# A hybrid decoder trunk on one core: the two halves of attention in the other order, and one weight split made in four pieces

## The chip, the core and the metric

The program runs on one core of a Trainium2 chip. The core has TensorE (PE, with its weight loads shown apart as PEld), VectorE (DVE), ScalarE (ACT), GpSimd (POOL), SyncE (SP, which only issues DMA here), and 16 DMA engines. The metric is device time in microseconds (us), the median of several executions; one further execution was recorded by the hardware profiler.

## What is computed

One sequence of 256 tokens, model width 1024, float32, two layers. Layer 0 is a gated linear recurrence (HGRN2) with a dense SwiGLU. Layer 1 is sparse attention with a top-2-of-8 expert SwiGLU. The change touches only the attention of layer 1:

```python
def block(i):                     # 128 queries: i = 0, 1
    lc = einsum(qi, k_cmp) + bias           # 15 compressed keys
    pc = masked_softmax(lc, dist_c >= 0);   o_cmp = einsum(pc, v_cmp)
    ls = einsum(qi, ks) + bias              # selected keys: here all causal ones
    ps = masked_softmax(ls, ...);           o_slc = einsum(ps, vs)
    lw = einsum(qi, kw) + bias_w            # window of 512: here all causal ones
    pw = masked_softmax(lw, ...);           o_win = einsum(pw, vw)
    return gq[..., 0:1] * o_cmp + gq[..., 1:2] * o_slc + gq[..., 2:3] * o_win
h = h + concat(heads) @ w_out               # "mixB": 1024 x 1024
```

There are 16 heads of width 64. Queries 0 to 127 see 128 keys, queries 128 to 255 see 256 keys. The two blocks are independent of each other until the output projection, which needs all heads of both.

## The kernel before

**Units.** Attention is worked off in 32 units, one for each block of 128 queries (`tt`) and head (`h`). The list `units` is made from `ORDER`, which is `(1, 0)` before: units 0 to 15 are the queries with 256 keys (called wide here, score tiles of 2 x 256 for the two branches), units 16 to 31 those with 128 keys (narrow, 2 x 128).

**One unit** goes through the engines like this. PE multiplies queries by keys for both branches into a PSUM bank `L` (three banks in rotation, two units per step). DVE adds the bias into an SBUF slot of `LB` (L1501), takes the row maxima (L1504), and two steps on makes the weight from the sum of the exponentials (L1573, L1574). ACT takes the exponentials (L1144, once per branch). The weights are multiplied in by POOL (L796); of even wide units the first branch is scaled by ACT instead (L1160). PE transposes the probabilities (L1965) into one of two `PT` banks. ACT copies them to SBUF (L1167 for one wide unit, L1171 for a pair of narrow ones). PE multiplies them by the values into an `OT` bank, eight heads to a bank, and ACT copies a full bank out (L909).

**The order on each engine is written out.** All four engines run a loop over `s`. PE, for even `s`: scores of units `s` and `s+1`, transposes of `s-4` and `s-3`, values of `s-6` and `s-5`. ACT: exponentials of `s`, the scaled copy of `s-1`, the copy of the transposed `s-4`. DVE: bias and maxima of `s`, weights of `s-1`. The compressed branch of a block (16 small products, a softmax on DVE and ACT, two transposes at L1952) stands at `s = 4` for the first block and `s = 12` for the second, and PE waits for its softmax ahead of the transposes of the next step. An engine that waits holds everything behind it in its list.

**The output projection** (`mixB`, four pieces of 256 columns) is made of three products of split float32 numbers: weight and input are each held as a high part (ACT rounds it, L519) and a low part (DVE subtracts it, L525). The weights lie in a ring of six slots and the splits in three pairs of buffers, so the splits of pieces 0, 1 and 2 can be made before or during attention. That of piece 2 is made inside the loop: the high part on ACT at `s = 6` (`refill(make_hi, act, ("qB", 3))`), the low part on DVE at `s = 9`. The rounding of the attention output (L953) and its low part (L1271) follow the last heads.

**After attention** come the projection, routing and eight passes over the expert weights (items), each 48 chunks of 896 KB that go through twelve buffers in the order in which PE uses them. SP fetches the first four chunks as the ring slots of the last weights come free; chunk 3 waits for the low part of `mixB` piece 2.

Of the kernel before, what the change touches and what calls it, by code (L numbers as in the profile page):

```python
# [25 lines left out]
F32 = mybir.dt.float32  # L26
# [3 lines left out]
ALU = mybir.AluOpType  # L30
ACT = mybir.ActivationFunctionType
# [6 lines left out]
TT = T // P  # L38
# [11 lines left out]
FK = FFN // P  # L50

HB, G, HP, DH = 16, 4, 4, 64
ORDER = tuple(reversed(range(TT)))
CMP, STRIDE, HID = 32, 16, 256
NCMP = T // STRIDE - 1
ROWS_C = HB // 2 * NCMP
# [27 lines left out]
PER_ITEM = len(ITEM)  # L84
LAG = 4
KEPT = 6
assert PER_ITEM % DEEP == 0
EPS = 1e-6
HTOK = (4, 5, 0, 1)
# [184 lines left out]
def trunk(nc, ins, out):  # L274
# [5 lines left out]
    with ctx:  # L280
# [7 lines left out]
        ring = sb("ring", [P, RING, SLOT])  # L288
# [205 lines left out]
        def halves_used(eng, name):  # L494

            if name[0] == "dn" and name[1] < FFN // 256 - 1:
                eng.wait_ge(half_used, name[1] + 1)
            elif name[0] == "dn":
                filled(eng, ("down", 3))
            else:  # L500
                filled(eng, name)
# [3 lines left out]
        def raw_arrived(eng, name):  # L505
            s, k = RAW[name]
            eng.wait_ge(slot_ready[s], 16 * (k + 1))
            return ring[:, s, :]
# [12 lines left out]
        def make_lo(eng, name):  # L521

            m, k = PAIR[name]
            eng.wait_ge(hi_ready[m], k + 1)
            eng.tensor_tensor(w_lo[:, m, :], ring[:, RAW[name][0], :], w_hi[:, m, :].bitcast(F32), ALU.subtract).then_inc(lo_ready[m], 1)  # L525

        def refill(make, eng, name):

            n = SPLIT.index(name) + PAIRS
            if n < len(SPLIT):  # L530
                make(eng, SPLIT[n])
# [57 lines left out]
        def pv_release(eng, u):  # L589

            if u % 8 == 7:
                filled(eng, ("OT", u // 8))
            else:
                eng.wait_ge(pv_done, u - u // 8 + 1)
# [318 lines left out]
        def _(act):  # L913
# [224 lines left out]
            for s in range(len(units) + LAG):  # L1138
                if s < len(units):
                    w = P * (units[s][0] + 1)  # L1140
                    act.wait_ge(row_max, s + 1)
                    for br in range(2):
                        v = LB[:, s % KEPT, br, 0:w]
                        act.activation(v, v, ACT.Exp, bias=RM[:, s, br:br + 1], accum_out=RS[:, s, br:br + 1]).then_inc(exp_done, 1)  # L1144
                if s == 0:
                    k = filled(act, ("kcsum",))
                    act.activation(kcsq, ps[:, k, 0:G * NCMP], ACT.Ln, bias=eps[:, :], scale=1.0 / DH).then_inc(bank_free[k], 1)
                    evacuated(act, ("kcsum",))
                    act.activation(kcsq, kcsq, ACT.Exp, scale=-0.5).then_inc(rs_b, 1)
                if s == 6:  # L1150
                    refill(make_hi, act, ("qB", 3))
                if s in CMP_AT:
                    tt = CMP_AT.index(s)
                    act.wait_ge(pc_shift, ORDER.index(tt) + 1)
                    act.activation(PC[:, tt, :, :], PC[:, tt, :, :], ACT.Exp).then_inc(pc_exp, 1)
                if 1 <= s <= len(units) and not both_on_pool(s - 1):
                    u = s - 1
                    act.wait_ge(weight_ready, u + 1)
                    v = LB[:, u % KEPT, 0, 0:P * (units[u][0] + 1)]
                    act.activation(v, v, ACT.Copy, scale=RW[:, u, 0:1]).then_inc(p_ready, 1)  # L1160
                if s >= LAG:
                    u = s - LAG
                    if units[u][0]:
                        k = filled(act, ("PT", u))
                        if u >= 4:
                            pv_release(act, u - 4)
                        act.activation(PTB[:, u % 4, :], ps[:, k, :], ACT.Copy).then_inc(bank_free[k], 1)  # L1167
                    elif u % 2 == 1:
                        k = filled(act, ("PT", u - 1))
                        pv_release(act, u - 4)  # L1170
                        act.activation(PTB[:, u % 4 - 1:u % 4 + 1, 0:T], ps[:, k, :].rearrange("p (u n) -> p u n", u=2), ACT.Copy).then_inc(bank_free[k], 1)  # L1171
                    if u % 8 == 7 and u > 8:
                        heads_out(act, u // 8 - 1)
# [61 lines left out]
        def _(dve):  # L1235
# [303 lines left out]
            for s in range(len(units) + 1):  # L1539
                if s - 3 in CMP_AT:  # L1540
                    tt = CMP_AT.index(s - 3)
                    k = filled(dve, ("PCT", tt))
                    dve.tensor_copy(PCT[:, tt, :, :], ps[0:ROWS_C, k, 0:T].rearrange("p (a t) -> p a t", a=2)).then_inc(bank_free[k], 1)
                if s == 1:
                    dve.wait_ge(rs_b, 7)
                    evacuated(dve, ("kc",))
                    dve.wait_ge(keys_zero, 1)
                    for par in range(2):
                        half = slice(DH * par, DH * par + DH)
                        last = dve.scalar_tensor_tensor(KCZ[half, :, par, :], KCT[half].rearrange("p (g n) -> p g n", g=G), cols[half, ROW_K:ROW_K + 1],  # L1550
                                                        kcsq[half].rearrange("p (g n) -> p g n", g=G), ALU.mult, ALU.mult)
                    last.then_inc(norm_b, 1)
                if s == 4:
                    k = filled(dve, ("vc",))
                    wide = [ROWS_C, HB // 2, DH]
                    for a in range(2):
                        last = dve.tensor_tensor(VCZ[:, 4 * a:4 * a + 4, :].rearrange("p j (r d) -> p (j r) d", r=2),
                                                 ps[0:ROWS_C, k, DH * a:DH * a + DH].unsqueeze(1).to_broadcast(wide),
                                                 K("own")[0:ROWS_C].unsqueeze(2).to_broadcast(wide), ALU.mult)
                    last.then_inc(bank_free[k], 1)  # L1560
                if s == 9:
                    refill(make_lo, dve, ("qB", 3))
                if 2 < s < len(units):
                    biased(s)
                if s in CMP_AT:
                    cmp_scores(CMP_AT.index(s))
                if s - 1 in CMP_AT:
                    cmp_weights(CMP_AT.index(s - 1))
                if s >= 1:
                    u = s - 1  # L1570
                    tt, h = units[u]
                    dve.wait_ge(exp_done, 2 * u + 2)
                    link(dve.reciprocal(RW[:, u, :], RS[:, u, :]))  # L1573
                    dve.tensor_tensor(RW[:, u, :], RW[:, u, :], gates[:, tt, 3 * h + 1:3 * h + 3], ALU.mult).then_inc(weight_ready, 1)  # L1574
# [591 lines left out]
```

## Time and profile before

| what | value |
| --- | --- |
| median of 3 runs | 1432.58 us (1430.47 to 1433.01) |
| the profiled execution, its own time | 1433.25 us |
| its span (first to last instruction) | 1431.6 us |
| mean granted TensorE clock | 0.979 |
| PE busy | 1379.3 us (96%) |
| DVE, ACT, POOL busy | 428.4, 307.9, 149.3 us |
| DMA | 452.08 MB, mean 316 GB/s |

The span is split by what the program does: attention's loop lies between 427 and 500 us, the output projection and routing up to 539 us, and the expert passes fill the rest. Busy time of an engine says how much it had to do in a stretch; the idle time in front of an instruction, with the engine that ended it, says who was late.

### The profile page before, as it was taken

The numbers are of one execution on the slowest core, as the hardware profiler recorded it, in microseconds if no ns is written. First come the engines' busy times: TensorE is split into PE (matmuls) and PEld (weight loads), VectorE is DVE, ScalarE is ACT, GpSimd is POOL, SyncE is SP. The second block draws the span as 40 slices with busy tenths as digits, with TensorE's granted clock in tenths as the row PEclk, the third lists the DMA queues.
The fourth block names the chain that finished last, engine by engine and source line by source line (L and its number), as shares of the span: only waits on it lengthen the run. The fifth ranks groups of instructions, "written<-read, shape, count | busy, mean of one in ns | idle before, by whom it ended". The sixth has DMA issues, their size and how long they took to land.

```text
span 1431.6 us, 36077 instructions
## 1 busy us (share of the span) xinstructions
PE 1379.3 (96%) x16146; PEld 826.2 (58%) x16146; DVE 428.4 (30%) x614; ACT 307.9 (22%) x497; POOL 149.3 (10%) x223
## 2 busy tenths in 40 slices
PE   7999999999998899999999999999999999999995
PEld 7999999998985593343343343343343343344343
DVE  5986565556458730110110110110110110110120
ACT  5735534434457821000000000000000000000000
POOL 0500100000304714001001001001001001001001
PEclk9999999999997989999999999999999999999997
DMA  8853365555957057999999999999999999999993
GB/s 270 265 178 119 122 214 190 184 177 162 203 170 267 1 207 301 402 418 401 418 418 398 419 418 402 419 418 402 419 418 401 419 418 402 418 418 395 418 398 144
DMA packets 132305, 452.08 MB, mean 316 GB/s; under 512 B 12563, under 2 KB 74236, under 8 KB 132162
## 3 DMA queue, kind: packets, MB, share of 16 engines
q1 hardware_dynamic: 126386, 435.11, 78.5%
q0 software_dynamic: 5600, 14.62, 4.1%
q8 instruction: 127, 2.08, 0.6%
q10 hardware_dynamic: 176, 0.14, 0.0%
q14 instruction: 16, 0.13, 0.0%
HBM read 436.46 MB, written 11.80 MB: 313 GB/s over the span
## 4 chain that ended last, share of the span: by engine, by line
PE 87%; DMA 6%; DVE 3%; ACT 2%; issue 1%; POOL 0%; SPq 0%; POOLq 0%; ACTq 0%; DVEq 0%
PE ps L1661 87%; DMA more<-in_moe_w_gu 4%; DMA ring<-in_moe_w_down 2%; DVE arena L1501 1%; DMA ring<-in_a_w_in 1%; DVE arena L1504 1%; ACT x_hi L934 1%; DMA arena<-item_rows,arena 0%; PE ps L1965 0%; POOL arena L796 0%; DVE w_lo L525 0%; ACT arena L1144 0%; SPq L687 0%; PE ps L1773 0%; ACT between L1171 0%
## 5 line engine op out<-in xcount | busy, mean ns | idle before, releaser
L1661 PE MATMUL ps<-more,arena 128*32 128x448 f32 x3456 | 330.0, 539 | 4.1 <-DMA more<-in_moe_w_gu 4.0
L1661 PE MATMUL ps<-ring,arena 128*32 128x448 f32 (+1 forms) x2752 | 266.0, 539 | 1.2 <-ACT arena L1213 1.2
L1630 DVE TENSOR_TENSOR arena<-arena,ps 128x448 f32<-128x448 f32 x48 | 29.8, 621 | 769.4 <-PE ps L1661 765.2
L1661 PEld LDWEIGHTS ps<-more,arena 128*32 128x32 f32 x3456 | 105.1, 110 | 224.9 <-issue 214.3
L1661 PE MATMUL ps<-ring,between 128*32 128x256 f32 x3360 | 189.4, 379 | 0.6 <-DMA ring<-in_moe_w_down 0.6
L1661 PEld LDWEIGHTS ps<-ring,arena 128*32 128x32 f32 (+1 forms) x2752 | 86.5, 111 | 171.7 <-issue 161.2
L525 DVE TENSOR_TENSOR w_lo<-ring,w_hi 128x2048 fp32r<-128x2048 f32 x67 | 153.6, 2295 | 78.1 <-ACT w_hi L519 78.0
L1661 PEld LDWEIGHTS ps<-ring,between 128*32 128x32 f32 x3360 | 105.3, 110 | 86.8 <-issue 8.2
L519 ACT ACTIVATE w_hi<-ring 128x2048 fp32r<-128x2048 f32 x67 | 127.6, 1910 | 97.3 <-PE ps L1661 89.6
L1661 PE MATMUL ps<-more,between 128*32 128x256 f32 x2016 | 115.3, 379 | 0.0
L1224 ACT ACTIVATE arena<-ps 128x448 f32<-128x448 f32 x48 | 26.1, 544 | 414.0 <-PE ps L1661 414.0
L1661 PE MATMUL ps<-x_hi,w_hi 128*128 128x256 f32 x672 | 96.8, 295 | 7.6 <-ACT x_hi L934 5.0
L1231 ACT ACTIVATE arena<-ps 128x512 f32<-128x512 f32 (+1 forms) x16 | 7.0, 488 | 428.0 <-PE ps L1661 428.0
L885 POOL DMA_DIRECT2D item_rows<-arena x32 | 17.6, 549 | 756.1 <-ACT arena L1231 753.2
L1661 PEld LDWEIGHTS ps<-x_hi,w_hi 128*128 128x128 f32 x672 | 88.1, 199 | 12.9 <-issue 7.2
L1661 PEld LDWEIGHTS ps<-more,between 128*32 128x32 f32 x2016 | 64.3, 110 | 44.8
L1661 PE MATMUL ps<-x_lo,w_hi 128*128 128x256 f32 x672 | 88.4, 285 | 0.0
L1661 PE MATMUL ps<-x_hi,w_lo 128*128 128x256 f32 x672 | 87.5, 283 | 0.0
L1661 PEld LDWEIGHTS ps<-x_lo,w_hi 128*128 128x128 f32 x672 | 84.8, 194 | 0.0
L1661 PEld LDWEIGHTS ps<-x_hi,w_lo 128*128 128x128 f32 x672 | 83.7, 192 | 0.0
L1661 PE MATMUL ps<-hid,w_hi 128*128 128x256 f32 x352 | 63.8, 283 | 0.0
L1661 PEld LDWEIGHTS ps<-hid,w_hi 128*128 128x128 f32 x352 | 54.9, 192 | 0.0
(271 smaller groups left out, 1111.8 us busy)
## 6 DMA issues: line engine op xcount, KB each, us to landing
more<-in_moe_w_gu SPq DMA_DIRECT2D x144, 896.0 KB, 19.9
ring<-in_moe_w_gu SPq DMA_DIRECT2D x112, 896.0 KB, 19.6
ring<-in_moe_w_down SPq DMA_DIRECT2D x80, 896.0 KB, 20.1
more<-in_moe_w_down SPq DMA_DIRECT2D x48, 896.0 KB, 20.1
ring<-in_ffn_w_gu SPq DMA_DIRECT2D x22, 1024.0 KB, 5.1
ring<-in_a_w_in SPq DMA_DIRECT2D x16, 1024.0 KB, 11.7
ring<-in_ffn_w_down SPq DMA_DIRECT2D x11, 1024.0 KB, 4.9
ring<-in_w_kv SPq DMA_DIRECT2D x6, 1024.0 KB, 5.0
```

Source lines behind the costliest of these rows:

```text
L519: eng.activation(w_hi[:, m, :], src, ACT.Copy).then_inc(hi_ready[m], 1)
L525: eng.tensor_tensor(w_lo[:, m, :], ring[:, RAW[name][0], :], w_hi[:, m, :].bitcast(F32), ALU.subtract).then_inc(lo_ready[m], 1)
L885: pool.dma_start(rows_i[:, :, PIECE * n:PIECE * n + PIECE].rearrange("o (a t) d -> t (o a) d", t=32), yt[32 * n:32 * n + 32, :, :]).then_i ...
L934: last = act.activation(x_hi[:, T * c:T * c + T], hT[:, c, :], ACT.Copy, scale=cols[:, gain + c:gain + c + 1])
L1224: act.activation(SU[:, a, :], ps[:, b, 0:QUARTER], ACT.Silu).then_inc(bank_free[b], 1)
L1231: act.activation(yt[:, groups, :], ps[:, b, 0:PIECE * (2 - n)].rearrange("p (a d) -> p a d", d=PIECE), ACT.Copy).then_inc(bank_free[b], 1)
L1501: dve.tensor_tensor(lb, ps[:, k, 0:2 * w].rearrange("p (b t) -> p b t", b=2), BD[:, h:h + 1, T - w:T].to_broadcast([P, 2, w]), ALU.add).th ...
L1504: dve.reduce_max(RM[:, s, :], lb, AX.X, negate=True).then_inc(row_max, 1)
L1630: dve.tensor_tensor(SU[:, a, :], SU[:, a, :], ps[:, b, 0:QUARTER], ALU.mult).then_inc(bank_free[b], 1)
L1661: return pe.matmul(o, w, x, start=start, stop=stop, **kw)
```

## The change

`ORDER` is turned round: units 0 to 15 are now the narrow ones (queries with 128 keys), units 16 to 31 the wide ones. Everything that is derived from `ORDER` follows: which units share a `PT` bank, which are scaled by POOL alone, the bank numbers and the counts of the semaphores. The split of `mixB` piece 2 is no longer one instruction on each engine, but four of 512 columns: on ACT behind the exponentials of `s` = 8 to 11, on DVE ahead of the bias of `s` = 16 to 19.

```diff
-ORDER = tuple(reversed(range(TT)))
+ORDER = tuple(range(TT))
...
+PARTS, HI_AT, LO_AT = 4, 8, 16
...
+        def hi_part(eng, name, part):
+            src = raw_arrived(eng, name)
+            m, k = PAIR[name]
+            halves_used(eng, PAIR_USER[m][k - 1])
+            last = eng.activation(w_hi[:, m, columns(part)], src[:, columns(part)], ACT.Copy)
+            if part == PARTS - 1:
+                last.then_inc(hi_ready[m], 1)
+        def lo_part(eng, name, part):
+            m, k = PAIR[name]
+            eng.wait_ge(hi_ready[m], k + 1)
+            last = eng.tensor_tensor(w_lo[:, m, columns(part)], ring[:, RAW[name][0], columns(part)], w_hi[:, m, columns(part)].bitcast(F32),
+                                     ALU.subtract)
+            if part == PARTS - 1:
+                last.then_inc(lo_ready[m], 1)
...
-                if s == 6:
-                    refill(make_hi, act, ("qB", 3))
+                if HI_AT <= s < HI_AT + PARTS:
+                    hi_part(act, ("mixB", 2), s - HI_AT)
...
-                        pv_release(act, u - 4)
+                        if u >= 4:
+                            pv_release(act, u - 4)
...
-                if s == 9:
-                    refill(make_lo, dve, ("qB", 3))
+                if LO_AT <= s < LO_AT + PARTS:
+                    lo_part(dve, ("mixB", 2), s - LO_AT)
```

Lines of the changed kernel are numbered 22 or 23 higher in this stretch: L1166 there is L1144 here, L1189 and L1194 are L1167 and L1171, L1524 and L1527 are L1501 and L1504, L1988 is L1965; L536 and L544 are the new pieces.

ACT before, steps `s` = 4 to 7 of the loop: exponentials of 256 keys, scaled copies, copies of transposed units, and the whole high part (L519) between units 6 and 7.

```order
L1144 ACTIVATE arena<-arena 128x256 x2
L1155 ACTIVATE arena<-arena 128x240
L1167 ACTIVATE between<-ps 128x512
L1144 ACTIVATE arena<-arena 128x256 x2
L1160 ACTIVATE arena<-arena 128x256
L1167 ACTIVATE between<-ps 128x512
L1144 ACTIVATE arena<-arena 128x256 x2
L519 ACTIVATE w_hi<-ring 128x2048
L1167 ACTIVATE between<-ps 128x512
L1144 ACTIVATE arena<-arena 128x256 x2
```

ACT in the changed kernel, at the high part of the same weight:

```order
L1166 ACTIVATE arena<-arena 128x128 x2
L536 ACTIVATE w_hi<-ring 128x512
L1166 ACTIVATE arena<-arena 128x128 x2
L536 ACTIVATE w_hi<-ring 128x512
L1194 ACTIVATE between<-ps 128x2x256
L1166 ACTIVATE arena<-arena 128x128 x2
L536 ACTIVATE w_hi<-ring 128x512
L1166 ACTIVATE arena<-arena 128x128 x2
L536 ACTIVATE w_hi<-ring 128x512
L1194 ACTIVATE between<-ps 128x2x256
```

The exponentials around it are half as wide, no scaled copy stands between them, and one copy serves two units.

DVE before, around the low part (L525), which stands ahead of unit 9, among wide units:

```order
L1573 RECIPROCAL arena<-arena 128x2
L1574 TENSOR_TENSOR arena<-arena 128x2
L525 TENSOR_TENSOR w_lo<-ring,w_hi 128x2048
L1501 TENSOR_TENSOR arena<-ps,arena 128x512
L1504 TENSOR_REDUCE arena<-arena 128x2
```

DVE in the changed kernel, at the passage from the narrow to the wide units (the first two of four pieces, ahead of units 16 and 17):

```order
L1566 COPY arena<-ps 120x256
L1524 TENSOR_TENSOR arena<-ps,arena 128x2x128
L1527 TENSOR_REDUCE arena<-arena 128x2
L1596 RECIPROCAL arena<-arena 128x2
L1597 TENSOR_TENSOR arena<-arena 128x2
L544 TENSOR_TENSOR w_lo<-ring,w_hi 128x512
L1524 TENSOR_TENSOR arena<-ps,arena 128x512
L1527 TENSOR_REDUCE arena<-arena 128x2
L1596 RECIPROCAL arena<-arena 128x2
L1597 TENSOR_TENSOR arena<-arena 128x2
L544 TENSOR_TENSOR w_lo<-ring,w_hi 128x512
```

The low part is now among the first four wide units, one piece ahead of each.

PE before, from the last scores (units 30 and 31) to the last values:

```order
L1661 MATMUL ps<-arena 128x256 x2
L1965 MATMUL ps<-const,arena 128x128 x4
L1661 MATMUL ps<-arena,between 128x128
L1661 MATMUL ps<-between,arena 64x128 x4
L1965 MATMUL ps<-const,arena 128x128 x4
L1661 MATMUL ps<-arena,between 128x128
L1661 MATMUL ps<-between,arena 64x128 x4
```

PE in the changed kernel, the same place:

```order
L1684 MATMUL ps<-arena 128x512 x2
L1988 MATMUL ps<-const,arena 128x128 x8
L1684 MATMUL ps<-arena,between 128x128
L1684 MATMUL ps<-between,arena 64x128 x8
L1988 MATMUL ps<-const,arena 128x128 x8
L1684 MATMUL ps<-arena,between 128x128
L1684 MATMUL ps<-between,arena 64x128 x8
```

What is left behind the last scores is twice as much: eight transposes and eight value products for each pair of units.

## Rows read from the trace of the kernel before

**Rows 1.** The chain that ended last, behind attention: start us, us, what.

```profile
500.27 17.46 PE ps L1661 x194
...
540.00 647.98 PE ps L1661 x8565
...
1188.13 25.29 DMA more<-in_moe_w_gu
```

**Rows 2.** Windows: stretch, PE, PEld, DVE, ACT, POOL busy (count), granted clock, DMA share, GB/s.

```profile
426.95:443.97 17.02, 13.85 (x58) 8.39 (x57) 15.30 (x34) 12.47 (x39) 5.46 (x6) 0.71 0.98 339
443.97:470.64 26.67, 21.87 (x166) 15.31 (x166) 20.48 (x51) 18.75 (x53) 15.13 (x15) 0.87 0.48 166
470.64:489.91 19.27, 17.23 (x161) 12.16 (x159) 14.82 (x57) 17.04 (x66) 16.63 (x27) 1.00 0.00 1
489.91:500.27 10.36, 7.86 (x64) 5.24 (x62) 4.91 (x16) 8.34 (x26) 5.32 (x10) 1.00 0.01 2
...
457.00:462.00 5.00, 5.00 (x33) 3.05 (x31) 1.70 (x5) 2.98 (x11) 2.32 (x3) 0.66 0.05 19
...
434.00:448.00 14.00, 13.04 (x58) 9.05 (x58) 13.07 (x37) 9.67 (x29) 8.41 (x10) 0.51 1.00 344
```

**Rows 3.** Groups by line and shape, 426 to 500 us: busy us, mean ns | idle before.

```profile
L796 POOL TENSOR_SCALAR arena<-arena 128x256 f32<-128x256 f32 x24 | 23.9, 1005 | 49.7 <-DVE arena L1574 49.5
...
L1501 DVE TENSOR_TENSOR arena<-ps,arena 128x512 f32<-128x512 f32 x16 | 11.0, 687 | 6.1 <-PE ps L1661 6.1
L1504 DVE TENSOR_REDUCE arena<-arena 128x2 f32<-128x512 f32 x16 | 11.0, 686 | 0.5
...
L1501 DVE TENSOR_TENSOR arena<-ps,arena 128x256 f32<-128x256 f32 x16 | 6.8, 425 | 3.1 <-PE ps L1661 2.9
L1504 DVE TENSOR_REDUCE arena<-arena 128x2 f32<-128x256 f32 x16 | 6.7, 420 | 0.6
...
L519 ACT ACTIVATE w_hi<-ring 128x2048 fp32r<-128x2048 f32 x2 | 3.8, 1898 | 0.0
...
L1271 DVE TENSOR_TENSOR x_lo<-xn,x_hi 128x512 fp32r<-128x512 f32 x3 | 2.0, 689 | 4.2 <-ACT x_hi L953 4.2
```

**Rows 4.** Timeline around the low part and unit 9: start us, us, what.

```profile
451.03 2.28 DVE L525 TENSOR_TENSOR w_lo<-ring,w_hi 128x2048 fp32r<-128x2048 f32 x1
451.21 4.71 POOL L796 TENSOR_SCALAR arena<-arena 128x256 f32<-128x256 f32 x3 [2.49 <-DVE arena L1574]
...
454.67 0.51 ACT L1144 ACTIVATE arena<-arena 128x256 f32<-128x256 f32 x1 [2.21 <-DVE arena L1504]
...
454.83 0.69 DVE L1501 TENSOR_TENSOR arena<-ps,arena 128x512 f32<-128x512 f32 x1
...
455.67 0.49 ACT L1160 ACTIVATE arena<-arena 128x256 f32<-128x256 f32 x1
456.07 0.58 ACT L1167 ACTIVATE between<-ps 128x512 f32<-128x512 f32 x1
...
456.42 0.69 DVE L1501 TENSOR_TENSOR arena<-ps,arena 128x512 f32<-128x512 f32 x1
...
456.79 0.63 PE L1965 MATMUL ps<-const,arena 128*128 128x128 f32 x4 [2.34 <-ACT between L1167]
```

**Rows 5.** Timeline of PE in the wide half.

```profile
443.97 0.68 PE L1952 MATMUL ps<-const,arena 128*120 128x128 f32 x2 [0.96 <-DVE arena L1537]
...
448.28 1.13 PE L1661 MATMUL ps<-arena 64*128 64x512 f32 x4
...
459.22 4.00 PE L1661 MATMUL ps<-arena 64*128 64x512 f32 x20
...
463.06 1.07 PE L1965 MATMUL ps<-const,arena 128*128 128x128 f32 x8
...
465.31 1.13 PE L1661 MATMUL ps<-arena 64*128 64x512 f32 x4
```

**Rows 6.** Timeline of PE, the last values.

```profile
497.29 0.66 PE L1661 MATMUL ps<-between,arena 128*64 128x128 f32 x8
```

More of the change, by code:

```diff
@@ L525, in make_lo, with columns @@
             eng.tensor_tensor(w_lo[:, m, :], ring[:, RAW[name][0], :], w_hi[:, m, :].bitcast(F32), ALU.subtract).then_inc(lo_ready[m], 1)
+        def columns(part):
+            return slice(part * 2048 // PARTS, (part + 1) * 2048 // PARTS)
+        def hi_part(eng, name, part):
[12 more added lines that the diff above has]
+                last.then_inc(lo_ready[m], 1)
         def refill(make, eng, name):
```

## The prediction

> **What bounds the kernel now.** I read the chain that ended last first. Behind attention it is one run of PE work from 500.27 us, through projection, routing and the expert passes, and only at 1188.13 us does it turn to the transfers of expert weights [rows 1]. The expert passes are fed through twelve buffers that PE frees, so their fetches start when PE starts, and a shift of attention's end should reach the end of the program one to one. Nothing else depends on the order: chunk 3 of the expert weights waits for the low part of `mixB` piece 2, which will come some 15 us later than now, at about 470 us, but PE uses that chunk only in the expert passes, behind the routing (540 us lies in their first chunk). So the question is the 73.32 us between the first scores (426.95) and the point from which `mixB` runs unbroken (500.27).
>
> The windows by stage divide them [rows 2]. Stage A, 17.02 us: until PE gets the compressed softmax of the first block. DVE is busy 15.30 of it. Stage B, 26.67 us: from there to the first narrow scores; it holds the scores of wide units 8 to 15. Stage C, 19.27 us: the narrow scores, units 16 to 30; PE, ACT and POOL are all busy 16.6 to 17.2 us, so this stage is balanced. Stage D, 10.36 us: the end, behind the last scores. Stages A and B are not balanced. From 434 to 448 the clock is at 0.51, the lower level of 1.2 GHz, after PE had idled through the small steps ahead of it; between 457 and 462 it falls a second time (0.66 in that window), behind a wait of 2.34 us. That wait is the one to look at: the low part holds DVE for 2.28 us, so ACT's exponentials of unit 9 wait 2.21 us, the copy of transposed unit 5 stands behind them on ACT, and PE needs that copy's bank [rows 4].
>
> What the order changes is which units meet which conditions. Now the wide units cover the stages with latencies and low clock, and narrow ones end the loop. After, the narrow units meet the latencies, which do not shrink with them, and the wide ones end it.
>
> **Stage A after.** DVE carries it. A narrow unit is cheaper there by 687 - 425 + 686 - 420 = 528 ns [rows 3]. Units 0 to 5 are in this chain: -3.2 us. Against it, unit 2 can't start before its scores, which stand behind the small products on PE, and DVE now arrives there early: I give back 0.7 us. 17.0 - 2.5 = 14.5 us. The bounds are 13.8 (nothing given back) and 16.
>
> **Stage B after** (narrow units 8 to 15). PE first has the compressed transposes (0.68 us, low clock [rows 5]), one pair of transposes and one pair of values. Before, these took 448.28 - 443.97 = 4.3 us; the halves of them that depend on the number of keys shrink, but a DVE copy is waited for: 3.9 us. Then pairs 8 and 10. A narrow pair takes 19.27 / 8 = 2.4 us at full clock [rows 2]; at low clock PE needs almost double. The high part adds two ACT pieces to each, some 0.5 us apiece (a quarter of the 1.9 us of the whole rounding [rows 3]), where ACT also has a pair of exponentials and a copy. I take 3.6 and 2.9 us: 6.5. Pairs 12 and 14 carry the second block's compressed branch. Before, they took 470.64 - 459.22 = 11.4 us; DVE is in that path with four to five units, so -2.4: 9.0 us. Sum 19.4 us. Below: were DVE alone the limit (busy 20.48 us of 26.67 before, less eight units at 0.53 and the 2.3 us of the low part), about 14 to 16 us. Above: a second fall of the clock as between 457 and 462 adds 1.5.
>
> **Stage C after** (wide units 16 to 30). Two limits count. DVE needs 456.42 - 454.83 = 1.6 us for a wide unit [rows 4]; a piece of the low part adds 0.69 (a two-input operation of 512 columns in SBUF takes 689 ns [rows 3]), so units 16 to 19 take 2.3 us each. DVE is 0.85 us behind PE when the stage begins (unit 15): 0.85 + 4 x 2.3 = 10.05 us. Behind the fourth come ACT's exponentials, scaled copy and copy, 456.65 - 454.67 = 2.0 us, that PE waits for, less the last 0.3, and one pair of narrow values (1.0): the fourth pair's scores start at 12.8 us. From there the limit is the loop through two `PT` banks: scores 1.16 us, DVE units s and s+1 1.4 + 0.3 + 1.3 us, ACT 2.0 us until the copy of unit s-3 frees its bank, then transposes of s-1 and values 0.63 + 1.34. That is 8.1 to 8.3 us for two pairs, 4.15 for one, although PE's own work is only 1.13 + (465.31 - 463.06) = 3.4 [rows 5]. Four pairs: 16.6. Sum 29.4 us. Bounds: seven pairs at PE's 3.4 are 23.8; with the low parts added to the wait at full, 31.
>
> **Stage D after.** PE has scores (1.16), three times transposes and values of a wide pair (2.25 each), one last pair of values (1.34): 9.25 us. Two of the transposes wait for ACT copies that stand behind the exponentials of units 29 and 31: 1.25 + 1.05 us, and 0.3 of small gaps. Then as before from the last values to the unbroken run: 500.27 - 497.95 = 2.3 us [rows 1, 6]. 14.1 us. The bounds are 11.9 without the two waits and 15.
>
> **One rule weighed.** The row: a piece in one instruction made PE wait 2.34 us [rows 4]. The Trainium skill, page Perfetto Trace Analysis, section Optimizing Scalar/DVE Operations, says: "If Scalar/Vector aren't saturated, but are causing bubbles on other engines, breaking up instructions may allow work to be completed sooner." By it the four pieces would fill idle DVE time and save those 2.3 us, and C would be 26.6 us. By the rows DVE is the late engine in units 16 to 19, and I charge the pieces in full. Against the place speaks another row: three scalings of POOL took 4.71 us beside the low part, where the mean is 1.0 [rows 3, 4]. The skill's page SBUF — State Buffer, section Who interferes with whom, has it that a DVE instruction with two SBUF inputs contends with a GpSimd instruction that reads SBUF; the trace agrees. POOL has 2.8 us of work for a wide pair of 4.15 us, so I charge nothing.
>
> **The sum.** 14.5 + 19.4 + 29.4 + 14.1 = 77.4 us for 73.3: +4.1 us. The wait for the low part (2.3) and the second low clock (3.5 us at half, some 1.7) are already gone in it. The profiled execution took 1433.25 us, 0.67 more than the median; I set the 4.1 on the median: **1436.7 us**.
>
> **Rivals.**
> *Even.* The narrow pairs keep their 2.4 us in the front as well, because DVE and ACT run ahead while PE is slow: B is 16 instead of 19.4, net +0.7, 1433.3 us. For it: DVE has slack there once the low part is gone. Against: PE at low clock until about 448, and ACT's pieces. Chance 0.26 (with all that ends within 0.2%, what this kernel's measurement can tell from no change, about 2.9 us).
> *Faster.* The `PT` wait does not bind in the second half, since no compressed branch and no low clock disturb the wide units there. Place: PE's transposes of odd units. Price: seven pairs at 3.4 us (-5.6) and the two waits of the end (-2.3): net -3.8, 1428.8 us. It decides when the wide pairs average under 3.5 us. Before, the one wide pair without a whole low part or a compressed branch took 4.46 us (448.28 to 452.74), which speaks against. Chance 0.16.
> *Slower still: the clock falls in the wide half.* With 4.15 us for 3.4 of work and waits of 1 to 2 us in units 16 to 19, PE idles there much as it did ahead of 457. 14 us at half clock, as after 434 [rows 2], hold 2.2 wide pairs at 1.85 x 3.4 = 6.3 us instead of 3.4 pairs: +4.8, 1441.5 us. The skill's page TensorE: Matmul & The Clock Gate, section HAM oscillation, describes idle gaps that bring the low clock back; both falls here agree. Chance 0.11.
> *My forecast*, 2.9 to 7 us slower: chance 0.47.
>
> **Numbers.** Slower by over 0.2%: 0.47 + 0.11 = 0.58. Same: 0.26. Faster: 0.16. The range 1430.5 to 1441 leaves out half of the faster case and most of the clock case. The likeliest one's own range is 1435.5 to 1439.5.
>
> **What would show it.** Stage A right: PE gets the first compressed transposes near 441.5. B: first wide scores near 461 (457 for "even"). C: the last wide scores near 490, pairs 4.1 to 4.5 us apart, transposes of odd units waiting for ACT's copy. D: `mixB` unbroken from about 504.4; the start of the expert passes shifted by the same amount, some 4 us. What would make me wrong: a wide pace under 3.5 us, a front that is not slowed by the low clock, or clock levels that differ from what I took.

## The result: 1437.05 us, 0.36% slower

| | median us | lowest to highest | runs |
|---|---|---|---|
| before, beside it | 1432.21 | 1429.74 to 1433.13 | 7 |
| changed | 1437.05 | 1434.68 to 1438.69 | 7 |

The ratio is 1.0036, with a 95% interval of 1.0026 to 1.0045. The change run once more in the experiments gave 1.0023 (1.0013 to 1.0034), so its real size is near 0.3%, or 4 us; the two intervals together allow 2 to 6 us. The profiled execution took 1436.55 us, its span 1434.8 us.

**The stages in the profile after.** The windows by stage of the changed kernel; the columns are those of [rows 2], and the cuts are the same events: first scores, first compressed transposes, first scores of the second half, last scores, unbroken `mixB`.

```profile
425.67:440.98 15.31, 11.60 (x55) 8.28 (x53) 12.18 (x35) 10.25 (x37) 4.72 (x8) 0.62 0.99 334
440.98:458.64 17.66, 14.40 (x107) 10.53 (x107) 12.71 (x48) 11.59 (x45) 10.75 (x19) 0.85 0.69 235
458.64:489.46 30.82, 24.77 (x180) 15.12 (x179) 25.36 (x64) 23.98 (x79) 21.33 (x24) 0.89 0.09 31
489.46:503.34 13.88, 10.98 (x108) 8.19 (x107) 5.30 (x13) 10.96 (x27) 5.48 (x6) 1.00 0.00 1
```

The chain that ended last, behind attention (it answers to [rows 1]):

```profile
503.34 17.46 PE ps L1684 x194
```

Against before, stage A is 1.71 us shorter (15.31 for 17.02), B 9.01 shorter (17.66 for 26.67), C 11.55 longer (30.82 for 19.27) and D 3.52 longer (13.88 for 10.36): together +4.35 us. This profile's attention began 1.28 us earlier than that of before (425.67 for 426.95), so the unbroken `mixB` is only 3.07 us later (503.34 for 500.27), and the span is 3.2 us longer (1434.8 for 1431.6). From there to the last instruction both take the same, 931.3 and 931.5 us, so what attention loses reaches the end one to one, as the chain said. Over all profiles here this rest is 931.2 to 933.0 us.

**PE in the wide half.** The timeline of PE, which answers to [rows 5]; in brackets stands the wait and what ended it.

```profile
458.64 1.13 PE L1684 MATMUL ps<-arena 64*128 64x512 f32 x4
...
465.96 0.66 PE L1684 MATMUL ps<-between,arena 128*64 128x128 f32 x8 [1.71 <-ACT between L1194]
466.55 1.88 PE L1684 MATMUL ps<-arena 64*128 64x512 f32 x4
...
476.53 1.13 PE L1684 MATMUL ps<-arena 64*128 64x512 f32 x4
...
479.53 0.63 PE L1988 MATMUL ps<-const,arena 128*128 128x128 f32 x4 [1.27 <-ACT between L1189]
...
481.33 1.13 PE L1684 MATMUL ps<-arena 64*128 64x512 f32 x4
484.66 1.13 PE L1684 MATMUL ps<-arena 64*128 64x512 f32 x4
...
487.66 0.63 PE L1988 MATMUL ps<-const,arena 128*128 128x128 f32 x4 [1.28 <-ACT between L1189]
489.46 1.13 PE L1684 MATMUL ps<-arena 64*128 64x512 f32 x4
...
495.78 0.63 PE L1988 MATMUL ps<-const,arena 128*128 128x128 f32 x4 [1.37 <-ACT between L1189]
```

Scores of 64x512 begin each pair. From 476.53 they are 4.80, 3.33 and 4.80 us apart. The pair from 481.33 to 484.66 is one in which PE did not wait: 3.33 us. Where PE waits in this part, it is in front of transposes (L1988) for ACT's copy of a transposed wide unit (L1189), 1.3 us each time. The timeline of ACT shows why the copy comes late:

```profile
483.94 0.51 ACT L1166 ACTIVATE arena<-arena 128x256 f32<-128x256 f32 x1 [1.23 <-DVE arena L1527]
...
485.54 0.51 ACT L1166 ACTIVATE arena<-arena 128x256 f32<-128x256 f32 x1
...
486.05 0.49 ACT L1166 ACTIVATE arena<-arena 128x256 f32<-128x256 f32 x1
...
486.54 0.49 ACT L1182 ACTIVATE arena<-arena 128x256 f32<-128x256 f32 x1
486.94 0.57 ACT L1189 ACTIVATE between<-ps 128x512 f32<-128x512 f32 x1
```

The copy at 486.94 needs only transposes that PE had ended by 483.5. But it stands in ACT's program behind the exponentials of newer units (L1166) and a scaled copy (L1182). ACT sat idle for 1.23 us until DVE's maxima (L1527) let the exponentials at 483.94 start, and worked without a gap from there to the copy. PE needs the bank, so PE waits for DVE through ACT.

**The pieces.** The timeline of DVE in units 16 to 19: the four pieces of the low part (L544), and one of the passes over scores between them.

```profile
459.61 0.68 DVE L544 TENSOR_TENSOR w_lo<-ring,w_hi 128x512 fp32r<-128x512 f32 x1
460.21 0.68 DVE L1524 TENSOR_TENSOR arena<-ps,arena 128x512 f32<-128x512 f32 x1
...
461.80 0.68 DVE L544 TENSOR_TENSOR w_lo<-ring,w_hi 128x512 fp32r<-128x512 f32 x1
...
463.99 0.68 DVE L544 TENSOR_TENSOR w_lo<-ring,w_hi 128x512 fp32r<-128x512 f32 x1
...
466.18 0.69 DVE L544 TENSOR_TENSOR w_lo<-ring,w_hi 128x512 fp32r<-128x512 f32 x1
```

They are 2.19 us apart, where a wide unit without a piece takes 1.6 us [rows 4]: DVE has no gap here for a piece to fill.

### The profile page after: what moved, and what is told of

The parts are those of the page before. It is cut to its first block, busy times and chain, and to the rows that moved or that the text cites. A ratio compares the mean times of both kernels' runs of the same rounds, so it can differ in the third digit from the quotient of the medians.

```text
span 1434.8 us, 36080 instructions
## 1 busy us (share of the span) xinstructions
PE 1377.6 (96%) x16146; PEld 828.5 (58%) x16146; DVE 428.4 (30%) x617; ACT 307.9 (21%) x500; POOL 149.3 (10%) x223
## 3 DMA queue, kind: packets, MB, share of 16 engines
q8 instruction: 127, 2.08, 0.6%
## 4 chain that ended last, share of the span: by engine, by line
PE 87%; DMA 6%; ACT 2%; DVE 2%; issue 1%; POOL 0%; SPq 0%; POOLq 0%; ACTq 0%; DVEq 0%
PE ps L1684 86%; DMA more<-in_moe_w_gu 2%; DMA ring<-in_moe_w_gu 2%; DMA ring<-in_moe_w_down 2%; DMA ring<-in_a_w_in 1%; DVE arena L1524 1%; DVE arena L1527 1%; ACT x_hi L956 1%; ACT arena L1166 0%; DMA arena<-item_rows,arena 0%; PE ps L1988 0%; ACT w_hi L520 0%; ACT x_hi L986 0%; DVE w_lo L544 0%; ACT between L1189 0%
```

## Experiments

Theory: the order costs, because narrow units cannot fill the latencies of the front and wide units pay at the end; the wide pace is set by the loop through the two `PT` banks. Rivals: the split costs; the clock costs; the front, not the wide half, decides. Each kernel was executed 5 to 12 times beside the kernel before, in three groups with a median of the kernel before for each (1433.03, 1431.74 and 1432.91 us). Profiled executions differ from the medians of their kernels by up to 4.9 us, so the ratios judge and the profiles only explain.

### The order alone, the split whole

```diff
-                if HI_AT <= s < HI_AT + PARTS:
-                    hi_part(act, ("mixB", 2), s - HI_AT)
+                if s == 6:
+                    refill(make_hi, act, ("qB", 3))
...
-                if LO_AT <= s < LO_AT + PARTS:
-                    lo_part(dve, ("mixB", 2), s - LO_AT)
+                if s == 9:
+                    refill(make_lo, dve, ("qB", 3))
```

> The order turned round, the split of the third weight left whole (high part on ACT at s = 6, low part on DVE at s = 9, both now among narrow units). If the order alone costs (narrow units can't fill the waits of the front, wide ones end the loop): slower than before by 2 to 4 us; the last wide stretch is then free of the low part, so some 1 to 3 us better than the full change (1437.05). If the four pieces in the wide half are the cause: level with before, 1432 to 1433. If the pieces help: slower than the full change, 1438 to 1440.

Measured: 1437.23 us for 1433.03, ratio 1.0038 (1.0023 to 1.0052). The order alone costs all that the change costs. It is not 1 to 3 us better than the change, as I expected. The profile shows part of the reason: its stage C is short (27.15 us), but the whole low part (2.28 us of DVE), now beside narrow units, stretched POOL's scalings, eight of them taking 6.76 us in one row, and PE waited for them in stage B.

```profile
451.02 0.44 PE L1988 MATMUL ps<-const,arena 128*128 128x128 f32 x2 [1.63 <-POOL arena L818]
```

B took 19.11 us, against 17.66 in the change. In both the clock stayed at its upper level behind the last wait of B.

### The pieces alone, the order as before

```diff
-ORDER = tuple(range(TT))
+ORDER = tuple(reversed(range(TT)))
```

> Wide units first as before, the split in four pieces at s = 8 to 11 (ACT, wide units) and s = 16 to 19 (DVE, now narrow units). If the order is the cause of the loss: not slower than before, and 1 to 3 us faster, since the 2.34 us wait of PE behind the whole low part is gone (1430 to 1431.5). If the pieces themselves cost (0.47 us more DVE time, a DVE piece ahead of each of four units): slower by 1 to 3 us.

Measured: 1429.44 us for 1433.03, ratio 0.9981 (0.9972 to 0.999). In the old order this edit gains 0.2%; the order is what costs. Two things changed at once for DVE: the low part is in four pieces, and it moved from a wide unit (`s = 9`) to narrow ones (`s` = 16 to 19). No run moved it whole, so how much is the splitting and how much the place is not known. The profiled execution does not show where the gain comes from: it was the slowest of the eleven (1434.31 us), with stages A and B of 18.16 and 26.72 us.

### The pieces early, beside narrow units

```diff
-PARTS, HI_AT, LO_AT = 4, 8, 16
+PARTS, HI_AT, LO_AT = 4, 4, 8
```

> The change, but with the pieces four and eight steps earlier: high at s = 4 to 7, low at s = 8 to 11, all among narrow units. If the low part among the first wide units costs its full DVE time (4 x 0.69 us): 2 to 3 us faster than the full change, 1434 to 1435. If DVE only moves its idle time (the limit there is the loop through the two banks for transposes): within 1 us of it, 1436 to 1438.

Measured: 1435.37 us for 1433.03, ratio 1.0016 (1.0004 to 1.0028): 1.0 to 2.9 us less than in the two timings of the change, each against its own kernel before; the intervals overlap, so the sign is likely and the size is not known. It falls between my two cases and decides for neither.

### DVE's pieces cut to almost nothing

```diff
-            last = eng.tensor_tensor(w_lo[:, m, columns(part)], ring[:, RAW[name][0], columns(part)], w_hi[:, m, columns(part)].bitcast(F32),
+            few = slice(columns(part).start, columns(part).start + 8)
+            last = eng.tensor_tensor(w_lo[:, m, few], ring[:, RAW[name][0], few], w_hi[:, m, few].bitcast(F32),
```

> The change with the four DVE pieces cut to 8 of their 512 columns each (most of the low part of the third output weight is left out, stale values stand there). If the pieces in the wide half cost their DVE time: 2 to 3 us faster than the full change; stage C near 27 to 28 us with no second fall of the clock, as in the kernel with the order alone. If the clock falls there anyway: within 1 us of the full change.

This kernel leaves out most of the low part of one weight; it is only a measurement.

Measured: 1432.35 us for 1431.74, ratio 1.0010 (0.9996 to 1.0025), so 1.9 to 3.7 us less than the two timings of the change (the interval overlaps with that of the nearer one). In its profile the wide pairs run evenly from the start (scores on PE):

```profile
459.49 1.13 PE L1685 MATMUL ps<-arena 64*128 64x512 f32 x4
...
463.55 1.13 PE L1685 MATMUL ps<-arena 64*128 64x512 f32 x4
...
467.67 1.13 PE L1685 MATMUL ps<-arena 64*128 64x512 f32 x4
```

4.06 and 4.12 us a pair, where the change had 5.00 and 6.28. The first three pairs take 2.91 + 4.06 + 4.12 = 11.1 us, and 2.91 + 5.00 + 6.28 = 14.2 in the change (12.8 when it was run again). The clock was at 1.00 from 458 to 474 here, so the difference of 1.7 to 3.1 us holds the pieces and the fall of the clock that came with them.

### ACT's copies first

```diff
+            def wide_copy(u):
+                k = filled(act, ("PT", u))
+                if u >= 4:
+                    pv_release(act, u - 4)
+                act.activation(PTB[:, u % 4, :], ps[:, k, :], ACT.Copy).then_inc(bank_free[k], 1)
...
+                if s >= LAG and units[s - LAG][0]:
+                    wide_copy(s - LAG)
```

The copy of unit s-4 now stands ahead of the exponentials of s instead of behind them, in wide units only; the old place is emptied.

> The change, but ACT copies the transposed wide unit s-4 ahead of the exponentials of unit s, so that the copy no longer waits for DVE. If the loop through the two banks sets the pace of the wide pairs (4.1 to 4.5 us) and the two waits of the end: pairs fall towards 3.5 us and the end loses 1.5 to 2.5 us, total 3 to 6 us faster than the full change (1431 to 1434). If DVE or PE's low clock sets it: within 1 us of the full change.

Measured: 1432.38 us for 1433.03, ratio 0.9998 (0.9987 to 1.0009). The same instructions in another order on one queue give back what the change costs, to within the interval. Scores on PE, late in the wide half:

```profile
479.25 1.13 PE L1687 MATMUL ps<-arena 64*128 64x512 f32 x4
...
482.58 1.13 PE L1687 MATMUL ps<-arena 64*128 64x512 f32 x4
...
485.92 1.13 PE L1687 MATMUL ps<-arena 64*128 64x512 f32 x4
```

Pairs are 3.33 and 3.34 us apart: PE's own pace. This profiled execution was the slowest of its kernel's runs (1436.87 us), with the clock at the lower level for parts of 458 to 466 (0.61) and of 474 to 482 (0.79); the pace behind that is what the rows are for.

### Copies first in the kernel before

The same edit on the kernel before, without the new order and without pieces.

> The kernel before (wide units first, whole split) with ACT copying the transposed wide unit s-4 ahead of the exponentials of s. If the bank loop costs wherever the wide units stand: 2 to 4 us faster than before (1429 to 1431), PE's 2.34 us wait behind the low part gone. If it only binds when the wide units end the loop: level with before.

Measured: 1429.27 us for 1431.74, ratio 0.9983 (0.9971 to 0.9995). That is less than it gives in the new order (0.9998 is 0.38% below the change's 1.0036 and 0.25% below its 1.0023). There are as many wide units here, but they stand where the compressed branch and the low part hold PE back as well, which I take for the reason. The one wide pair that neither disturbs took 4.46 us before (448.28 to 452.74) and takes 3.33 now:

```profile
445.27 1.13 PE L1664 MATMUL ps<-arena 64*128 64x512 f32 x4
...
448.60 1.13 PE L1664 MATMUL ps<-arena 64*128 64x512 f32 x4
```

The wait behind the whole low part is not gone, as I had expected; it is 1.79 us for 2.34.

### Old order, pieces and copies first

The change with the old order (as in the second experiment) and with `wide_copy`.

> Wide units first, split in four pieces, and copies first. If both gains add: 4 to 6 us faster than before, 1427 to 1429. If both remove the same wait of 2.34 us: as the pieces alone, 1429 to 1431.

Measured: 1427.02 us for 1431.74, ratio 0.9972 (0.9961 to 0.9982): faster than both kernels. Pieces (0.19%) and copies (0.17%) would add to 0.36%, which the interval of the measured 0.28% allows: the first case, that they add, fits better than the second. The stages by the same cuts:

```profile
424.21:441.24 17.03, 13.92 (x59) 8.45 (x57) 15.31 (x34) 12.83 (x40) 5.46 (x6) 0.71 0.98 330
441.24:462.22 20.98, 19.66 (x166) 14.76 (x166) 17.59 (x49) 18.13 (x54) 12.45 (x14) 0.91 0.49 174
462.22:481.63 19.41, 17.64 (x160) 12.09 (x159) 17.78 (x62) 17.44 (x68) 18.50 (x28) 1.00 0.15 49
481.63:491.46 9.83, 7.36 (x62) 4.95 (x60) 4.37 (x16) 7.87 (x26) 5.32 (x10) 1.00 0.01 2
```

B is 20.98 us for 26.67, and PE is busy 19.66 of it. C and D are those of before (D ends here at the second group of `mixB` products, 0.52 us ahead of the unbroken run).

### The new order with both

The change with `wide_copy` and `PARTS, HI_AT, LO_AT = 4, 4, 8`: the best version of the new order.

> The new order with both things that helped it: copies first, and the pieces among narrow units (s = 4 to 7 and 8 to 11). If the two gains (about 5 and 2 to 3 us against the full change) add, the new order beats the kernel before by 2 to 3 us, 1429 to 1430, and stays 2 us behind wide units first with the same two. If only the end of the loop (stage D, 3.5 us longer) is left of the order's cost, the distance to wide units first is 3 to 4 us: 1430 to 1431.

Measured: 1432.92 us for 1432.91, ratio 0.9995 (0.9983 to 1.0007). Its stages:

```profile
426.15:441.46 15.31, 11.76 (x54) 8.43 (x52) 12.19 (x35) 10.77 (x39) 4.72 (x8) 0.61 0.98 342
441.46:459.40 17.94, 15.76 (x106) 11.37 (x107) 15.02 (x52) 11.39 (x44) 11.88 (x19) 0.76 0.80 277
459.40:483.62 24.22, 21.47 (x180) 13.77 (x178) 21.94 (x58) 22.54 (x75) 18.41 (x23) 1.00 0.01 2
483.62:497.09 13.47, 11.05 (x108) 8.17 (x107) 6.45 (x17) 11.72 (x31) 6.91 (x8) 1.00 0.01 1
```

With D counted to the same event, 0.52 us earlier (12.95 us), against the old order with the same repairs: A -1.72, B -3.04, C +4.81, D +3.12, together +3.2 us; by the ratios, 0.23%. The intervals of the two ratios just fail to touch. So with the wide half at PE's pace the order still costs: the front saves 4.8 us, the rear loses 7.9.

My expectation of 1429 to 1431 us was missed; the two gains did not add. Copies first alone had 0.9998, and with the pieces early as well it is 0.9995. Once the copies come first, the place of the pieces made no difference that these runs can tell (2 to 3 us could hide in the intervals). That fits the chain above: pieces make DVE late, and DVE's lateness reached PE through the copies.

### The clock held up in the front

Six extra products, whose results nobody reads, stand on PE where it idled through the small steps ahead of the first units (twelve instructions in the trace). `n` is 2 behind the first scores, 1 and 1 ahead of the waits of the hidden layer, 2 ahead of the scores of unit 4.

```diff
+            def idle_work(bank, n):
+                for _n in range(n):
+                    mm(ps[:, bank, 0:T], ident, hT[:, 0, :], True, True)
```

> The change with six extra products (128 x 256 float32, results overwritten) where PE idles ahead of the first units, in banks that are free there. If the low clock from 432 to 446 follows from that idling: the clock stays at its upper level longer, stages A and B shrink from 33 to 29 or 30 us, total 2 to 4 us faster than the full change. If PE was not what the front waited for (DVE carries stage A): stage A unchanged or 0.5 us longer, B 1 to 2 us shorter. If the extra work delays the small products: slower by up to 2 us.

Measured: 1437.35 us for 1431.74, ratio 1.0041 (1.0027 to 1.0056). The windows of stages A and B, and the end of A on PE:

```profile
424.23:438.39 14.16, 11.02 (x66) 7.40 (x64) 11.96 (x35) 10.17 (x37) 4.70 (x8) 0.85 0.99 335
438.39:457.15 18.76, 15.81 (x107) 11.60 (x107) 13.75 (x52) 12.17 (x47) 11.74 (x20) 0.77 0.67 241
```

```profile
438.39 0.68 PE L1975 MATMUL ps<-const,arena 128*120 128x128 f32 x2 [2.66 <-DVE arena L1560]
```

The clock in A rose from 0.62 to 0.85 and A shortened by 1.15 us. The largest part of that is DVE's wait for the scores of unit 2, 0.91 us (its bias starts at 429.74) where the change has 1.69. But PE then waited 2.66 us for DVE, ran at the low level behind that wait (0.68 us for the two transposes, 0.44 at the upper level), and B took 18.76 us, where the change has 17.66 and 19.00 in its two profiles. Nothing came out in the median. None of my three cases had this: A got shorter, B did not.

### The same in the best version

> Wide units first, pieces, copies first, and the six extra products ahead of the first units. In the new order the extra products gained nothing. If the low clock of the front matters more to wide units (PE's work there is twice as much): 1 to 3 us faster than without them. If the clock falls anyway once DVE makes PE wait: within 1 us of 1427.

Measured: 1429.41 us for 1432.91, ratio 0.9968 (0.9954 to 0.9981), against 0.9972 without the products: no difference. Here the clock stayed up through stage A (the first row), and what PE gained went into a wait for DVE (the second):

```profile
427.79:445.14 17.35, 12.56 (x70) 7.72 (x68) 15.39 (x34) 12.84 (x40) 5.48 (x6) 1.00 0.98 325
```

```profile
445.14 0.43 PE L1978 MATMUL ps<-const,arena 128*120 128x128 f32 x2 [3.74 <-DVE arena L1563]
```

With PE's clock up, DVE carries stage A. The profile does not show that the extra products held the clock: in the kernel before with copies first, which has none, it was at 0.99 in the same stage.

### The change once more

> The full change once more, beside the others. If the fall of the clock among the wide units (466 to 474 us in its profile) belongs to it: the profile shows it again, stage C near 30 us. If it is chance: stage C near 28 to 29 us in this profile. The time should be 0.3 to 0.4% above the kernel before in either case.

Measured: 1436.46 us for 1432.91, ratio 1.0023 (1.0013 to 1.0034). Its stages, for what repeats and what does not:

```profile
426.62:441.93 15.31, 11.38 (x54) 8.11 (x52) 12.17 (x35) 10.24 (x37) 4.72 (x8) 0.63 0.97 336
441.93:460.93 19.00, 15.89 (x107) 11.78 (x107) 13.99 (x52) 12.42 (x49) 11.99 (x21) 0.77 0.63 216
460.93:489.99 29.06, 24.11 (x181) 14.53 (x179) 23.38 (x58) 23.19 (x74) 19.12 (x21) 0.94 0.10 33
489.99:503.34 13.35, 10.43 (x107) 7.89 (x105) 5.38 (x16) 10.99 (x28) 6.42 (x8) 1.00 0.01 1
```

A and D agree to 0.01 us (13.35 + 0.52 for 13.88); B and C differ by 1.3 and 1.8 us, with other clocks in them. The fall of the clock in the wide half came again, but smaller, and C is 29.06 us, between my two cases. (D ends here, as above, 0.52 us ahead of the unbroken run.)

## Why the prediction was right, step by step

The forecast was 1436.7 us, +4.1; measured were +4.84 and +3.55 by the medians (1.0036 and 1.0023), and +4.35 in the stages of the profile. The mechanism was the one forecast, and so was the sign.

| stage | forecast | after | change again |
|---|---|---|---|
| A | 14.5 | 15.31 | 15.31 |
| B | 19.4 | 17.66 | 19.00 |
| C | 29.4 | 30.82 | 29.06 |
| D | 14.1 | 13.88 | 13.87 |
| sum | 77.4 | 77.67 | 77.24 |

The four stages are less good than their sum. In the first profile A is 0.8 us over my number, B 1.7 under, C 1.4 over and D 0.2 under: that my 77.4 came out as 77.67 is in part luck. When the change was run again the four were off by 0.8, 0.4, 0.3 and 0.2 us.

**Stage A** was mis-sized by 0.8 us, and in the same place every time (15.31 or 15.32 in seven profiles of the new order without extra products). The saving on DVE was right, what is given back was not: I took 0.7 us for the scores of unit 2, and 3.2 - 1.7 = 1.5 us were given back. DVE waited 1.69 us for these scores, which PE made at the low level of the clock (1.23 us for the four products of unit 2 and 3, where the first four took 0.70); with the clock up there, in the run with extra products, DVE waited 0.91 and A was 14.16 us:

```profile
429.40 0.42 DVE L1524 TENSOR_TENSOR arena<-ps,arena 128x256 f32<-128x256 f32 x1
...
431.95 0.42 DVE L1524 TENSOR_TENSOR arena<-ps,arena 128x256 f32<-128x256 f32 x1 [1.69 <-PE ps L1684]
```

**Stage B** was 19.4 by a low clock until about 448. The low clock lasted until about 446.5 (0.52 in 440.98 to 446.50, then 1.00 to the end of the stage), and each part was shorter than I had it: 3.46 us for 3.9 until the next scores, 6.07 for 6.5 for pairs 8 and 10, 8.13 for 9.0 for pairs 12 and 14. When run again the first two parts were the same, 3.46 and 6.07 us, and the last took 9.47. So the two profiles do not differ at the beginning of B but behind one wait: when run again, the clock fell behind PE's wait for the second block's softmax, which cost 1.34 us. That is the second fall for which I had put 1.5 us above the sum. The wait in the first profile:

```profile
457.02 0.44 PE L1975 MATMUL ps<-const,arena 128*120 128x128 f32 x2 [2.00 <-DVE arena L1560]
```

All eight profiles of the new order have this wait, 2.00 or 2.01 us long; in four of them (again, pieces early, copies first, extra products) the clock is low behind it and B takes 18.76 to 19.00 us, in three it is not and B takes 17.66 to 17.94, and in the order alone it is not and B takes 19.11, with the whole low part in it. The "even" case wanted 16 us, and none went below 17.66.

The sign I gave, first wide scores near 461, came at 458.64 and 460.93; 1.28 us of the first is the earlier start, and A and B together took 32.97 and 34.31 us for 33.9.

**Stage C.** Three parts of it can be read. The first three pairs: forecast 12.8 us to the fourth pair's scores, measured 14.2 and 12.8. The pieces on DVE in full: right, by the row of 2.19 us between them (2.3 forecast) and by the run that cuts them (1.9 to 3.7 us, the clock's part included). The loop through two `PT` banks: right in mechanism and size. I forecast 4.15 us a pair; without disturbance it alternates 4.25 and 3.88 (4.06) in the order alone, and 4.80 and 3.33 (4.07) in the change. The mean is 4.06 or 4.07 in all six profiles of the new order that leave ACT's copies in their old place. What I had not seen is that it is not the banks but the place of the copy in ACT's queue that makes the loop long: with the copies first, two banks carry 3.33 us.

**Stage D** was right within 0.2 us. I had two waits for ACT copies, 1.25 and 1.05 us; there were three, of 0.29, 0.45 and 1.37, so 2.1 us for 2.3.

**The rule weighed.** The Trainium skill, page Perfetto Trace Analysis, section Optimizing Scalar/DVE Operations, has breaking up instructions help where the engine isn't saturated. The old order agrees as far as it goes: pieces beside narrow units gained 0.19%, with their move in it. Beside the wide units of the new order, where DVE has no gap, the pieces ended no better (1.0036 and 1.0023) than the whole split beside narrow units (1.0038); no run has the whole split beside wide units there. So charging the pieces in full was right. In weighing it I made a slip: 29.4 less the 2.3 us of the wait is 27.1; the 26.6 takes off the four pieces, 2.8 us. The Trainium skill's page SBUF — State Buffer, section Who interferes with whom, has a DVE instruction with two SBUF inputs contend with a GpSimd instruction that reads SBUF. The trace agrees again: one scaling of POOL beside a piece took 1.30 us, where the mean is 1.0 [rows 3].

```profile
464.17 1.30 POOL L818 TENSOR_SCALAR arena<-arena 128x256 f32<-128x256 f32 x1 [0.63 <-DVE arena L1597]
```

**The rivals.** "Faster" named 3.4 us a pair if the wait does not bind; it binds, and the number was right for the kernel in which it doesn't (3.33). "The clock falls in the wide half" happened in small: the clock was 0.57 from 466 to 474 here, and 0.80 and 0.79 in the two stretches from 458 to 474 in the run repeated. In both, PE waits of 1.7 and 2.0 us stand ahead of it, but waits of 1.5 and 2.0 us stand in the profiles without a fall as well, so they are not enough by themselves.

```profile
466.00:474.00 8.00, 7.14 (x34) 3.88 (x34) 5.58 (x15) 6.88 (x22) 5.87 (x6) 0.57 0.35 118
```

It did not cost the 4.8 us that I gave it: C was 1.4 us over my sum in one profile and 0.3 under in the other. The clock stayed at 1.00 from 458 to 474 in the order alone, with the pieces cut, and in the new order with both; it was 0.93 and 0.85 with the pieces early, so a fall there does not need pieces beside wide units.

**Open.** By its profile the order alone had a C of only 27.15 us and a sum 2.2 us below the change's, and yet its median is no better. Its profiled execution was the fastest of its five. Against the change's first profile it gains 3.7 us in C and gives 1.45 back in B. Whether its other executions had the clock fall in the wide half can't be seen, so what the pieces in the wide half cost against the whole split in the narrow half is not settled. Nor is how the 1.9 to 3.7 us that they cost against none divide between DVE's time and the clock: no profile has the pieces beside wide units and the clock up throughout.

## What to carry to other kernels

When a pipeline has large and small units, put the large ones where latencies are (a front with dependent small steps) and let small ones end it: here, with both repairs, the saving in front (4.8 us) is less than what the large units cost in their own half and in the drain (7.9 us). Before reordering work, look at the order within the queue of the engine that frees a buffer: a copy that needs only old data should not stand behind work that waits for new data, and moving it here was worth 0.1 to 0.2% in the old order and 0.3% in the new. Measure a split, its place and an order apart: here the pieces gained where they had moved beside narrow units, and beside wide ones no cost of theirs was seen any more once the copies came first.

## What the runs showed of the hardware

The clock's fall is not the same in two executions of one stretch of program. Stage A of the kernel before ran at 0.71 [rows 2] and that of the fastest version at 0.71; in the kernel before with only ACT's copies moved it was at 0.99, and PE, with the same 58 matrix instructions, was busy for 9.94 us in place of 13.85:

```profile
424.17:441.20 17.03, 9.94 (x58) 5.82 (x57) 15.31 (x34) 12.95 (x40) 5.48 (x6) 0.99 0.98 330
```

The stage took 17.03 us at the high clock and 17.02 at the low one: DVE carried it, and the low clock cost nothing. That holds only as long as the low clock does not reach work that DVE waits for. In the old order with the pieces alone, a kernel that is the same up to this point, the clock was at 0.62 in stage A, PE's products for units 2 and 3 took 2.08 us in place of 1.13, DVE waited 1.05 us for them (until 433.18), and the stage took 18.16 us.

The start of attention varies too, from 423.41 to 427.79 us over thirteen profiles of kernels that are equal up to that point. One profile of each kernel is therefore good for a mechanism and for stages that repeat to 0.01 us (A and D of the new order), not for a difference of 2 us in the total.
